# The down weights of the expert pairs move from SyncE's DMA queue to ScalarE's

### What is the reference?

```python
def expert_rows(args):
    xb, e = args
    return (jax.nn.silu(xb @ w_gate[e]) * (xb @ w_up[e])) @ w_down[e]
...
# w_gate, w_up: (DEPTH, 16, 1024, 512); w_down: (DEPTH, 16, 512, 1024), float32
for l in range(DEPTH):
    h = rmsnorm(x, norm1_gain[l])
    x = x + mixer_block(h, positions, ...)
    ...                      # h = rmsnorm(x); x = x + moe_ffn(h, ...)
```

### Which lines change?

The six weights of a pair are now issued by two engines. SyncE keeps slots 0 to 3 and 6 to 8, and issues for pair `it` slot 3 and then all three early slots, with no wait for `y_ps` among them. ScalarE issues slots 4 and 5 into its own DMA queue at the beginning of each pair but the first of a layer, behind the last `ys_hi` of the pair before; the wait for `y_ps` stands before each. The first pair's down weights stay with SyncE. Sizes, slots and what the engines compute are as they were.

```diff
-EARLY, EARLY_ODD, LATE = (0, 1, 2), (6, 7, 8), (3, 4, 5)
+EARLY, EARLY_ODD, LATE = (0, 1, 2), (6, 7, 8), (3,)
...
                 def pair(it, early_next):
 
-
-                    refill(LATE[:1], it)
-                    refill_early(early_next[:1], it + 1)
-                    refill(LATE[1:], it)
-                    refill_early(early_next[1:], it + 1)
+                    refill(LATE, it)
+                    refill_early(early_next, it + 1)
...
-                def pair(it, odd):
+                def down_weights(it):
+
+                    for slot in DOWN:
+                        e = 2 * (it % PAIRS) + slot % 2
+                        act.wait_ge(y_ps, it + BASE)
+                        act.dma_start(slot_mem(slot), w_down[l:l + 1, bass.ds(e, 1)].rearrange("o e p n -> p (o e n)"))\
+                            .then_inc(loaded[slot], 16)
+
+                def pair(it, odd, first=False):
+                    if not first:
+                        down_weights(it)
                     act.wait_ge(gate_ps, it + 1 + BASE)
...
                 for n in range(PAIRS - 2):
-                    pair(start + n, n % 2)
+                    pair(start + n, n % 2, first=n == 0)
```

### What did one profiled run look like?

One profiled execution on the slowest core, in us unless ns is written; L12 is line 12 of the kernel. 1 busy time (PEld: TensorE's weight loads), 2 busy tenths in 40 slices (PEclk: granted clock), 3 DMA queues, 4 the chain that ended last, 5 costly groups with the idle time before them and its releaser, 6 DMA issues.

```text
span 1178.1 us, 15860 instructions
## 1 busy us (share of the span) xinstructions
PE 1114.4 (95%) x6580; PEld 804.0 (68%) x6580; DVE 566.8 (48%) x890; ACT 465.9 (40%) x744; POOL 0.2 (0%) x4
## 2 busy tenths in 40 slices
PE   6899999999997999989989999999999989999997
PEld 4897888999985344333368978889999744443332
DVE  5567675555564123212166495745565632322222
ACT  5558466556542101000165774655655511110000
POOL 0000000000000000000000000000000000000000
PEclk9999899999999999999989998999999999999999
DMA  9433335253577999999954533442436779999994
GB/s 372 176 144 143 143 143 200 86 214 116 192 305 318 403 397 429 428 427 428 422 191 156 194 142 108 180 150 80 200 144 259 318 288 420 407 427 427 428 426 202
DMA packets 23959, 313.23 MB, mean 266 GB/s; under 512 B 3152, under 2 KB 3280, under 8 KB 5456
## 3 DMA queue, kind: packets, MB, share of 16 engines
q1 hardware_dynamic: 23888, 312.22, 65.6%
HBM read 311.16 MB, written 1.05 MB: 265 GB/s over the span
## 4 chain that ended last, share of the span: by engine, by line
PE 74%; DMA 11%; DVE 8%; ACT 5%; issue 1%; DVEq 0%; SPq 0%; ACTq 0%
PE slot L603 23%; PE slot L621 16%; PE M L914 12%; PE slot L945 9%; DMA ring_down<-in_w_down 9%; PE slot L810 3%; DVE w_lo L1332 2%; DMA ring_up<-in_w_up 2%; PE slot L874 2%; PE M L785 1%; PE M L763 1%; PE M L734 1%; PE slot L890 1%; PE M L711 1%; PE M L774 1%
## 5 line engine op out<-in xcount | busy, mean ns | idle before, releaser
L1332 DVE TENSOR_TENSOR w_lo<-ring,w_hi 128x1024 fp32r<-128x1024 f32 x199 | 239.5, 1223 | 163.1 <-ACT w_hi L992 162.5
L992 ACT ACTIVATE w_hi<-ring 128x1024 fp32r<-128x1024 f32 x200 | 208.1, 1053 | 130.6 <-PE slot L621 63.4
L603 PE MATMUL slot<-hT_hi,w_hi 128*128 128x256 f32 x640 | 186.5, 291 | 6.6 <-DVE w_lo L1332 6.4
L603 PE MATMUL slot<-hT_lo,w_hi 128*128 128x256 f32 x640 | 182.7, 286 | 0.0
L603 PE MATMUL slot<-hT_hi,w_lo 128*128 128x256 f32 x640 | 182.7, 285 | 0.0
L621 PE MATMUL slot<-w_hi,hT_hi 128*128 128x512 f32 x320 | 131.4, 411 | 4.6 <-DVE w_lo L1332 3.6
L945 PE MATMUL slot<-ring_down,arena 128*64 128x512 f32 x512 | 123.1, 610 | 12.6 <-DMA ring_down<-in_w_down 9.2
L603 PEld LDWEIGHTS slot<-hT_hi,w_hi 128*128 128x128 f32 x640 | 124.6, 195 | 8.5 <-issue 7.6
L621 PE MATMUL slot<-w_hi,hT_lo 128*128 128x512 f32 x320 | 127.7, 399 | 0.0
L621 PE MATMUL slot<-w_lo,hT_hi 128*128 128x512 f32 x320 | 127.6, 399 | 0.0
L603 PEld LDWEIGHTS slot<-hT_lo,w_hi 128*128 128x128 f32 x640 | 124.7, 195 | 0.3
(11 more groups left out here) (260 smaller groups left out, 1608.4 us busy)
## 6 DMA issues: line engine op xcount, KB each, us to landing
ring<-in_w_mix SPq DMA_DIRECT2D x48, 2048.0 KB, 8.1
ring_down<-in_w_down SPq DMA_DIRECT2D x32, 2048.0 KB, 15.7
arena<-in_w_gate SPq DMA_DIRECT2D x16, 2048.0 KB, 19.8
ring<-in_w_gate SPq DMA_DIRECT2D x16, 2048.0 KB, 15.3
ring_up<-in_w_up SPq DMA_DIRECT2D x16, 2048.0 KB, 16.5
ring<-in_w_up SPq DMA_DIRECT2D x8, 2048.0 KB, 20.8
ring_odd<-in_w_up SPq DMA_DIRECT2D x8, 2048.0 KB, 25.2
ring<-in_w_mix SPq DMA_DIRECT2D x8, 512.0 KB, 8.4
```

The source lines that it names most:

```text
L603: last = mm(o[:, (n * tiles + m) * T:(n * tiles + m + 1) * T], w[:, cc, m * P:(m + 1) * P], h[:, cc, :], start=cc == k == 0, stop=cc == ro ...
L992: A(piece_of(w_hi, i), source(i), ACT.Copy).then_inc(hi_ready.sem, 1)
L1332: v.tensor_tensor(piece_of(w_lo, i), source(i), piece_of(w_hi, i), ALU.subtract)\
```

### What were the times without the change?

| | |
|---|---|
| time, median of 3 runs | 1175.3 us (1173.4 to 1178.45) |
| the profiled execution, its own time | 1179.98 us |
| its span in the trace | 1178.1 us, mean granted clock 0.982 |
| PE busy | 1114.4 us, 95% of the span |
| ACT busy | 465.9 us, 40% |
| DVE busy | 566.8 us, 48% |
| read from HBM | 311.16 MB, 265 GB/s over the span |
| share of the chain that ended last | PE 74%, DMA 11%, DVE 8%, ACT 5% |

### Did it help?

The edit cost 2.0% of the run time.

The changed kernel takes 1201.4 us (1195.7 to 1203.9), beside 1176.9 us of the kernel before: the ratio is 1.0196, 95% interval 1.0157 to 1.0235. It is slower, by about 23 us, and lies above the range that was given (1173 to 1198); whether it is slower by 2% the interval leaves open.

What follows compares the result with a forecast made beforehand. Weight transfers were taken to bound the experts: about 29.4 us per pair, beside 25 to 26 for PE. Losses of about 8 us a layer, 16 in all, taken as 13, gave 1188 us, range 1173 to 1198.

Steps and rivals of the forecast that it cites:

- The main cause: Experts' stretch: early gate and up weights share the engines with down weights, needed within about 18 us of issue.
- The half share: Down weights in the experts: if both queues get half, their 9.8 us take 19.6, about 22 with issue and landing.
- the walk through the pairs: Each layer's experts: waits of about 2 and 4 us in pairs three and four, then a period of 29.4 us.
- Pair three: Third pair of a layer's experts: PE waits about 2 us for down weights, where it had no such wait.
- Pair two: Second pair of a layer's experts: no loss given, as waits were expected only from pair three on.
- pair four: Fourth pair of a layer's experts: PE waits about 4 us for down weights.
- the forecast 8: Sum of the losses in one layer's experts: about 8 us a layer, 16 us in all.
- dry for some 6 us: End of the experts' stretch: the DMA engines run dry for some 6 us before the last down weights are issued.
- The discount from 16 to 13 us: Whole kernel: of 16 us summed over the layers 13 were taken, since the queues' halves needn't be equal.
- The rival named in the prediction: Experts: ScalarE's short queue gets more than half, down weights land within 15 us, about 1169 us; faster had chance 0.12.
- What the change was to gain: Experts, SyncE at y_ps: at most the idle DMA time removed, 6% of 15 us, 0.9 us a layer.

### Why was the prediction right in its direction and too small?

The prediction was: slower, 1188 us, from 8 us a layer (16 in all, cut to 13), because the down weights would share the engines with the next pair's weights, come too late from the third of the eight pairs on, and leave the DMA engines dry before the last down weights. The kernel became 23 us slower (1201.4 beside 1176.9, ratio 1.0196 with 1.0157 to 1.0235), outside the range of 1173 to 1198.

**The main cause** is the one forecast. The down weights have one buffer, so they can be issued only when a pair has ended, and PE wants them about 18 us later: they have little slack. In the order before they had at most a part of SyncE's queue ahead of them. Since the change they share the 16 DMA engines with up to four transfers of gate and up weights, and land 22.9 us after issue in the third pair, where PE had not waited at all; each layer's experts take 10 to 12 us longer (222.7 instead of 212.6 us, and 224.3 instead of 212.2). Four results carry this. With the early weights (three of the four gate and up transfers of a pair) cut to a quarter, the old and the new arrangement take the same time (1158.6 and 1157.6 us). With the second queue alone, and the early weights released as late as before, the kernel takes 1232.8 us, and holding two of the competing transfers back until the first down matrix has landed brings that to 1193.5. With the early release alone, in one queue, the down weights stand behind the early ones, land 20 to 22 us after issue, and the kernel takes 1193.9 us, 1.1% more than before. So being late is enough, whether they are behind the other weights or beside them.

**The half share** held in the third pair. 4 MB take 9.8 us alone and about 19.6 at half rate; with issue and landing 22 was expected, and four waits in the second layer of the changed kernel showed 22.9, 22.7, 19.2 and 21.3. The traffic by queue shows the share itself. Between 1018 and 1038 us, in the third pair, it was (packets, MB, share of 16 engines; q1 is SyncE's queue, q10 ScalarE's):

```profile
q1 hardware_dynamic: 301, 4.41, 51.6%
q10 hardware_dynamic: 286, 4.18, 49.0%
```

That is 49% of the bytes for the down weights; while they were loading in pairs five to seven (1078 to 1096, 1110 to 1126 and 1137 to 1155 us) they got 54, 62 and 55%. The Trainium skill has a rule that fits this (DMA: Bandwidth & Descriptors, Queues, rings and completion order): each DMA engine takes turns, packet by packet, between the queues that it has work for. The total rate did not change: while the engines are full, the 40 slices of both profiles show 422 to 430 GB/s. The Trainium skill (DMA: Bandwidth & Descriptors, Issuing engines are not separate DMA queues) states that issuing from several engines saves only the time of issuing. The trace agrees: the rate did not rise, and ScalarE needs 0.87 us for two issues where SyncE needs 0.84.

**The step that failed** was the walk through the pairs, which added up PE's waits pair by pair, and two terms of it:

- Pair three was put at about 2 us and lost 7.0 (the gap between the two kernels grows from 2.3 to 9.3 us). PE could have begun with the down matmuls at 1035.2 and, but for the first few, began at 1039.8, about 4.6 us later. Then 29 down matmuls took 9.22 us instead of 6.65, 2.6 us more, at a granted clock that had fallen while PE waited. These are the changed kernel's windows, granted clock in the third column from the end:

```profile
1034.00:1040.00 6.00, 2.28 (x13) 1.16 (x13) 4.06 (x6) 0.60 (x1) 0.00 (x0) 0.85 1.01 429
1040.00:1042.00 2.00, 2.00 (x6) 0.53 (x6) 0.00 (x0) 0.00 (x0) 0.00 (x0) 0.50 1.02 434
1042.00:1044.00 2.00, 2.00 (x6) 0.47 (x4) 0.00 (x0) 0.00 (x0) 0.00 (x0) 0.50 1.02 434
1044.00:1046.00 2.00, 2.00 (x10) 0.68 (x8) 0.00 (x0) 0.00 (x0) 0.00 (x0) 0.76 0.98 418
```

  0.50 is the lower level, 1.2 GHz. PE had run nothing from 1036.3 to 1039.8 us, the clock fell at about 1038 and was back at about 1045, and a window of 2 us at the lower level has six matmuls where one at full clock (1046 to 1048) has twelve. The prediction had counted waits, and not that the stage waited for can start slow. The same happened behind other waits. These are the stages of down matmuls that ran slowly in the changed kernel, one line for each, first layer and then second, where 29 such matmuls take 6.65 us at full clock:

```profile
448.99 9.36 PE slot L942 x29
507.87 8.35 PE slot L942 x29
1039.77 9.22 PE slot L942 x29
1098.71 8.35 PE slot L942 x29
1156.80 8.35 PE slot L942 x29
```

  They cost 10.4 us. The kernel before has one in each layer (8.29 us instead of 6.65 and 8.78 instead of 7.09), 3.3 us together. So about 7 us of the 22 are the slow clock, a term that the prediction put at nothing.
- Pair two was put at nothing and lost 2.3. Its second up matrix is the fourth transfer in SyncE's queue, and PE wants it about 15.5 us after issue, sooner than the 18 us of the down weights, which now take half of the engines from it: it landed 17.65 us after issue (15.4 in the kernel before). I had asked only whether the down weights come in time, not what they delay.

Against this pair four was put at 4 us and lost 0.6, so by that point 6 us were forecast and 9.9 measured. The remaining 2 us of the forecast 8 were right (9.9 grew to 12.1), though not by the dry engines: "dry for some 6 us" was 7.9, but the weights issued after it came in time. The discount from 16 to 13 us was for unequal halves. The down weights did get more than half in pairs five to seven, but the total went the other way. Without the discount, and with pairs two to four sized as measured, the sum is about 24 us; the two layers show 22.

**The rival named in the prediction**, that ScalarE's short queue gets more than half, its weights land within 15 us and the time ends at 1169 us, did not occur: even at 62% of the bytes they took 19.2 us. What the change was to gain, no idle DMA time while SyncE sits at `y_ps` (0.9 us a layer at most), did not show in the second layer: between 1000 and 1010 us the changed kernel's DMA engines idle for about 1.9 us (shares 0.75 and 0.88), where those of the kernel before idle for 0.9, between 1005 and 1010.

**The two parts don't add.** Release alone costs 14 us, queue alone 53, both together 23. With the second queue, weights released early at least keep the engines busy; without the release, both queues are filled at about the same moment, the down weights still get only half (46 to 49% of the bytes in three pairs of that run), and then the engines wait (DMA share 0.10 over 4 us).

What stays open: of the 53 us of the second queue alone, the second layer's experts have 25.5, and some 7 of these are down matmuls at the lower clock (9.1 us beside 1.7 in the kernel before); how the rest divides into late landing and dry engines was not measured. Nor was it measured what makes up the 9 us between the early release alone (14 us) and the whole change (23).

### What carries over to other kernels?

When a stretch is bound by transfers, a second queue adds no rate; it changes only who waits. List each transfer's slack, the time from its earliest issue to its use, before moving it: one with little slack (here 18 us for a single buffer, beside about 22 us at half rate) suffers from any traffic ahead of it or beside it. A queue of its own that shares evenly didn't protect it here; holding two of the competing transfers back won 39 us against the run with the queue alone, but stayed 14 us above the kernel before. No run here put the down weights ahead of everything. Ask also what the moved transfer takes the rate from, and check the end of the stretch: rate spent on loading far ahead early is missing when the last transfers depend on the last results.

### What did the runs show of the hardware?

- A wait of PE can cost more than its length. After 3.5 us with nothing run the granted clock was 0.50 (1.2 GHz) for about the next 5 us, and the down matmuls behind that wait took 9.22 us for 29 instead of 6.65. Behind a wait of 2.0 us in the seventh pair they took 8.35 us; behind one of 3.1 us, in the run with the second queue alone, 6.65 us as at full clock. In that run, which has a wait in nearly every pair, the mean clock of the whole kernel was 0.964 beside 0.982 before.
- Two queues with full backlogs moved 422 to 430 GB/s in the full slices of the profile's page, as one queue did, and split the bytes 51 to 49 in the changed kernel's third pair.
- Down weights issued by ScalarE between its activations, or by SyncE, gave the same time within 0.3% once the transfers didn't bind (1157.6 and 1158.6 us).
